# A quartered scale row beside the first projection, banded pooling matrices, masks loaded later

### Which function is being tuned?

```python
cond = jax.nn.silu(c)
for i in range(DEPTH):
    mod = cond @ mod_w[i] + mod_b[i]                 # 2048 x 6144
    shift, scale, gate = jnp.split(mod, 3, axis=-1)
    h = rms_norm(x, norm_g[i]) * (1.0 + scale[:, None, :]) + shift[:, None, :]
    out = pool_branch(h, ...) if i == 0 else dsa_branch(h, ...)
    x = x + gate[:, None, :] * out

def pool_branch(h, w_in, w_grp, layer_scale, w_out):
    v, gate = jnp.split(h @ w_in, 2, axis=-1)
    # per group of 512 columns: mean over the last 2, 4, 8, 16 positions, minus v; then a 512 x 512 matrix
    mixed = jnp.concatenate(outs, axis=-1) * layer_scale
    return (mixed * jax.nn.silu(gate)) @ w_out
```

### What was edited?

The scale row of the first norm comes in four quarters of 512 columns, 32 pieces of 512 KB through eight slots (six for the last quarter), with two chunks of the first block of `pool_v` queued behind the last two pieces of each quarter. After quarter q is multiplied, its columns are made, four feature tiles of the norm are scaled and split, and TensorE runs two chunks; the pieces of the next quarter stand between chunks 0 and 1, 2 and 3, 4 and 5. x is loaded first on SyncE's queue, in two halves; the small vectors go out from GpSimd. The rotary angles are computed between quarters 0 and 1 on VectorE. The rides begin four chunks later and end in `group`, the first eight TensorE pieces of the second scale row move from `group` to `pool_gate` and `pool_out`, and the shift of the norm is added later in `group`. The pooling matrices come as bands of 128 and 272 columns, packed (400 columns for each window where there were 512), and the masks and the matrix for running sums (512 columns) are loaded where the residual is stored, behind `pool_out`.

```diff
...
-C_ID, C_TRI, C_CUM, C_ONE, C_FRQ = 0, 128, 512, 640, 768
+M0 = 32
+C_ID, C_ONE, C_FRQ = 0, 128, 256
-C_ALL = C_STK + 8
+C_TRI = C_STK + 8
+C_CUM = C_TRI + CAUS
+C_ALL = C_CUM + P
+BAND = P + max(WINDOWS)
...
     v, gate = first["pool_v"], first["pool_gate"]
-    at = [v + c for c in range(4, 32) for _ in range(2 if c in (11, 17, 23, 28) else 1)]
+    at = [v + c for c in range(8, 36) for _ in range(2 if c in (11, 17, 23, 28) else 1)]
     at += [gate + i * 9 // 8 for i in range(32)]
     at += [gate + 36 + i * 27 // 32 for i in range(32)]
-    return at, [first["group"] + i for i in range(8)] + [gate + 1 + i * 60 // 24 for i in range(24)]
+    return at, [gate + 1 + i * 60 // 32 for i in range(32)]
...
     for q in range(32):
-        if q < 4:
-            g = group + 4 + q
-        elif PE_PREV[q] is None:
-            g = group + RAW + (4 if PE_SLOT[q] < 2 else 5)
+        if PE_PREV[q] is None:
+            g = group + RAW + (4 if PE_SLOT[q] < 2 else 7)
+            if PE_SLOT[q] >= 4:
+                g = PHASES["pool_out"][0] * CPB + RAW + 1
         else:
             g = PE_CHUNK[PE_PREV[q]] + RAW + 3
-            if PE_SLOT[q] >= 4 and PE_PREV[q] < 4:
-                g = PHASES["pool_out"][0] * CPB + RAW + 1
         at.append(max(g, at[-1]) if at else g)
 PE_ISSUE = _pe_issue()
+M_SLOT = [m % 8 if m < 24 else (m - 24) % 6 for m in range(M0)]
+M_PREV = [max((p for p in range(m) if M_SLOT[p] == M_SLOT[m]), default=None) for m in range(M0)]
+M_LAP = [sum(M_SLOT[p] == M_SLOT[m] for p in range(m)) for m in range(M0)]
 RIDE_UNIT = (0, 2, 3)
...
-        amat = T[:, 2, 0:4 * NT * S].rearrange("p (g u t) -> p g u t", g=4, u=NT)
-        mod_raw = T[:, 1:3, :].rearrange("p a (s n) -> p (a s) n", n=D)
+        amat = T[:, 2, 0:4 * (P + BAND)].rearrange("p (g t) -> p g t", g=4)
+        mod_raw = [T[:, 1 + s // 4, s % 4 * 1024:s % 4 * 1024 + 1024] for s in range(8)]
+        q_raw = probs_t[:].rearrange("p a n -> p (a n)")
...
             sp.dma_start(csil[:], c[0].rearrange("(p k) -> p k", k=KC)).then_inc(c_landed, 16)
-            for k in range(KC):
-                if k >= 4:
-                    sp.wait_ge(mod_taken, k - 3)
-                sp.dma_start(mod_raw[:, k % 4, :], mws[0][:, 1, k, :]).then_inc(mod_landed[k % 4], 16)
+            for t, arrived in enumerate((x_landed, x_second)):
+                sp.dma_start(T0[:, t, :], x[0, t * P:(t + 1) * P, :]).then_inc(arrived, 16)
+            for m in range(M0):
+                if M_PREV[m] is not None:
+                    sp.wait_ge(mod_taken, M_PREV[m] + 1)
+                i, col, slot = m % 8, m // 8 * NBLK, M_SLOT[m]
+                sp.dma_start(mod_raw[slot].rearrange("p (k n) -> p k n", k=2), mws[0][:, 1, 2 * i:2 * i + 2, col:col + NBLK]
+                             ).then_inc(mod_landed[slot], 16)
+                if i >= 6:
+                    load(SOURCES["pool_v"], 0, m // 8 * 2 + i - 6, 0, first=True)
...
                         g = (B0 + b) * CPB + j
-                        load(SOURCES[name], b, j, B0 + b, first=g < RAW)
+                        if g >= RAW:
+                            load(SOURCES[name], b, j, B0 + b)
                         for q in range(len(RIDE_CHUNK)):
-                            if g == (RAW - 1, RAW - 1, RAW + 2, RAW + 4)[q] if q < 4 else g == RIDE_CHUNK[q - 4] + RAW:
+                            if g == RAW - 1 + q if q < 4 else g == RIDE_CHUNK[q - 4] + RAW:
                                 ride_first(q)
...
+            for v, row, n, src in (
+                (0, 0, 16, norm_g[0]), (0, 16, 16, norm_g[1]), (0, 32, 16, pool_scale[0]),
+                (0, 48, 16, norm_mix_pre_2[0]), (0, 64, 16, norm_ffn_pre_2[0]), (0, 80, 16, conv_b_2[0]),
+                (0, 96, 8, mlstm_norm_2[0]), (1, 0, 16, conv_w_2[0, 0]), (1, 16, 16, conv_w_2[0, 1]),
+                (1, 32, 16, conv_w_2[0, 2]), (1, 48, 16, conv_w_2[0, 3]), (1, 64, 16, mod_b[0, D:2 * D]),
+                (1, 80, 16, mod_b[1, D:2 * D]),
+            ):
+                pool.dma_start(stage[row:row + n, v, 0:P], src.rearrange("(r n) -> r n", n=P)).then_inc(vec_landed, 16)
             clear(2)
-            pool.wait_ge(mod_taken, KC)
+            pool.wait_ge(mod_taken, 24)
+            clear(0)
+            pool.wait_ge(mod_taken, M0)
             pool.dma_start(amat[:], windows).then_inc(amat_landed, 16)
-            clear(0)
-            pool.wait_ge(mod_taken, KC + PE_LAST + 1)
+            pool.wait_ge(mod_taken, M0 + PE_LAST + 1)
             clear(3)
             pool.wait_ge(combined, 4)
+            pool.dma_start(con[:, C_TRI:C_ALL], consts[:, C_TRI:C_ALL]).then_inc(masks_landed, 16)
             pool.dma_start(tokens(resid[0]), T0[:]).then_inc(res_stored, 16)
...
-            act.dma_start(con[:], consts).then_inc(con_landed, 16)
-            act.dma_start(T0[:], x[0].rearrange("(t p) n -> p t n", p=P)).then_inc(x_landed, 16)
+            act.dma_start(con[:, 0:C_TRI], consts[:, 0:C_TRI]).then_inc(con_landed, 16)
             nc.scalar.activation(csil[:], csil[:], ACT.Silu).then_inc(csil_ready, 1)
-            for v, row, n, src in (
...
-            ):
-                act.dma_start(stage[row:row + n, v, 0:P], src.rearrange("(r n) -> r n", n=P)).then_inc(vec_landed, 16)
+            for t, arrived in enumerate((x_landed, x_second)):
+                act.wait_ge(arrived, 16)
+                square(t, T0[:, t, :], ms[:, t:t + 1], xb_lo[:, 0:8, :].rearrange("p f t -> p (f t)"))
+            root(0, NT, summed=False)
             with nc.allow_non_contiguous_dma(reason="a position to a partition"):
-            act.wait_ge(x_landed, 16)
-            for t in range(NT):
-                square(t, T0[:, t, :], ms[:, t:t + 1], xb_lo[:, 0:8, :].rearrange("p f t -> p (f t)"))
-            root(0, NT, summed=False)
+            hi(0, 0)
+            def norm0(g):
+                act.wait_ge(q_scl, g + 1)
+                split_job(JOBS["norm0"] + g, SPLITS["norm0"] + g, XA, g, job_bank(g), scl[:, 0, :], g == 0)
+            norm0(0)
+            hi(0, 1)
+            hi(0, 2)
+            norm0(1)
             act.wait_ge(sin_in, 1)
             nc.scalar.activation(rot[:], rot[:], ACT.Sin).then_inc(rot_ready, 1)
-            hi(0, 0)
-            def norm0(g):
-                act.wait_ge(scl_ready, 1)
-                split_job(JOBS["norm0"] + g, SPLITS["norm0"] + g, XA, g, job_bank(g), scl[:, 0, :], g == 0)
-            def norm0_start():
-                norm0(0)
-                hi(0, 1)
-                norm0(1)
-                hi(0, 2)
...
-            phase("pool_v", pool_v, pool_job, first={2: norm0_start, 3: lambda: norm0(2), 5: lambda: norm0(3)})
+            phase("pool_v", pool_v, pool_job, first={4: lambda: norm0(2), 6: lambda: norm0(3)})
             def mixed(g):
-                act.wait_ge(mod_taken, KC + (2 if g < 2 else 4))
                 evac(T1[:, :, g * NBLK:g * NBLK + NBLK], A0 + g, B0 * CPB + 2 * g + 2)
...
                     mixed((o - 5) // 2)
-                if o >= 6 and o < 10:
-                    shift0(o - 6)
+                if o >= 9:
+                    shift0(o - 9)
             mixed(3)
+            shift0(2)
+            shift0(3)
...
-            scale_rows(0, 3, KC)
+            def quarter_scale(q):
+                bank, part = 3 - q % 2, slice(4 * q, 4 * q + 4)
+                dve.wait_ge(mod_taken, 8 * q + 8)
+                nc.vector.tensor_copy(q_raw[:, q * P:q * P + P], ps[:, bank, 0:P]).then_inc(q_rows, 1)
+                dve.wait_ge(q_sum, q + 1)
+                step(tt(scl[:, 0, part], ps[:, bank, S:S + 4], MODB[0][:, part], ALU.add))
+                step(tt(scl[:, 0, part], scl[:, 0, part], G0[:, part], ALU.mult))
+                dve.sem_inc(q_scl, 1)
+                norm0_low(q)
             lo(0, 0)
-            scale(0, 1, ps[:, 2, 0:KC], G0)
-            norm0_low(0)
+            quarter_scale(0)
             lo(0, 1)
-            norm0_low(1)
+            rotary_angles()
+            rotary_turns(cos, 0.25)
+            rotary_last()
             lo(0, 2)
+            quarter_scale(1)
             B0 = PHASES["pool_v"][0]
                 first_blk(B0 + b, {6: lambda: low_job(SPLITS["pool_v"] + b - 1, XB, b - 1, 4)} if b else
-                          {3: lambda: norm0_low(2), 5: lambda: norm0_low(3)})
+                          {4: lambda: quarter_scale(2), 6: lambda: quarter_scale(3)})
             def first_shift():
-                dve.wait_ge(mod_sum, 2)
+                dve.wait_ge(mod_sum, 1)
                 step(nc.vector.tensor_copy(vec3[:, 0:KC], ps[:, 6, 0:KC]))
...
             first_blk(PHASES["group"][0], {
-                4: shift_rows, 5: shift0_start, 6: lambda: shift0_next(0),
-                7: lambda: shift0_next(1), 8: lambda: shift0_next(2), 9: lambda: shift0_next(3)})
+                4: lambda: low_job(SPLITS["pool_v"] + 3, XB, 3, 4), 7: shift_rows, 8: shift0_start,
+                9: lambda: shift0_next(0), 10: lambda: shift0_next(1)})
```

(102 more changed lines are left out.)

### What did one profiled run look like?

One profiled execution on the slowest core, in us unless ns is written; L12 is line 12 of the kernel. 1 busy time (PEld: TensorE's weight loads), 2 busy tenths in 40 slices (PEclk: granted clock), 3 DMA queues, 4 the chain that ended last, 5 costly groups with the idle time before them and its releaser, 6 DMA issues.

```text
span 2355.6 us, 29822 instructions
## 1 busy us (share of the span) xinstructions
PE 2308.8 (98%) x10718; PEld 1870.5 (79%) x10718; DVE 1531.8 (65%) x1864; ACT 1134.6 (48%) x1371; POOL 298.3 (13%) x597
## 2 busy tenths in 40 slices
PE   6999999999999999999999999999999999999998
PEld 1877777888788878888888888888788888888886
DVE  2988888666797566775765444665665565565566
ACT  2444444454444456545455444454554444444444
POOL 0000000033300003200031000210221121121120
PEclk9999999999999999999999999999999999999999
DMA  9999997567698547756465766665676666666663
GB/s 393 398 373 378 378 397 253 186 194 215 216 391 268 166 150 235 232 179 187 140 203 167 240 192 193 212 199 169 213 216 204 201 212 196 207 213 195 209 209 112
DMA packets 263659, 547.14 MB, mean 232 GB/s; under 512 B 30188, under 2 KB 30452, under 8 KB 259576
## 3 DMA queue, kind: packets, MB, share of 16 engines
q1 hardware_dynamic: 241520, 510.40, 65.8%
q0 software_dynamic: 20368, 32.58, 4.2%
q10 hardware_dynamic: 1656, 2.66, 0.3%
HBM read 520.36 MB, written 6.30 MB: 224 GB/s over the span
## 4 chain that ended last, share of the span: by engine, by line
PE 79%; issue 10%; DVE 4%; DMA 3%; ACT 2%; POOL 1%; ACTq 0%; DVEq 0%; POOLq 0%
PE ps L2120 25%; PE ps L2122 25%; PE ps L2121 25%; POOL T L500 1%; DVE w_lo L1179 1%; DMA ifb<-in_f_bias 1%; PE ps L2204 1%; PE ps L2238 1%; DMA T<-T 1%; DMA T<-in_final_g 1%; ACT w_hi L569 0%; DMA wide<-gate_row 0%; PE ps L2308 0%; PE ps L2398 0%; PE ps L2421 0%
## 5 line engine op out<-in xcount | busy, mean ns | idle before, releaser
L1179 DVE TENSOR_TENSOR w_lo<-raw,w_hi 128x1024 fp32r<-128x1024 f32 x784 | 945.2, 1216 | 562.2 <-ACT w_hi L569 547.9
L569 ACT CAST w_hi<-raw 128x1024 fp32r<-128x1024 f32 x784 | 815.0, 1046 | 851.3 <-PE ps L2122 801.7
L2120 PE MATMUL ps<-w_hi,xa_hi 128*128 128x512 f32 x2176 | 854.3, 393 | 6.0 <-DVE w_lo L1179 4.9
L2122 PE MATMUL ps<-w_hi,xa_lo 128*128 128x512 f32 x2176 | 847.3, 389 | 0.0
L2121 PE MATMUL ps<-w_lo,xa_hi 128*128 128x512 f32 x2176 | 846.9, 389 | 0.0
L2120 PEld LDWEIGHTS ps<-w_hi,xa_hi 128*128 128x128 f32 x2176 | 408.5, 188 | 101.0 <-issue 9.7
L2122 PEld LDWEIGHTS ps<-w_hi,xa_lo 128*128 128x128 f32 x2176 | 408.5, 188 | 85.3
L2121 PEld LDWEIGHTS ps<-w_lo,xa_hi 128*128 128x128 f32 x2176 | 408.6, 188 | 83.0
L500 POOL DMA_DIRECT2D T<-T x576 | 283.0, 499 | 1170.1 <-DVE T L1279 1018.3
L2120 PE MATMUL ps<-w_hi,xb_hi 128*128 128x512 f32 x928 | 364.3, 393 | 2.2 <-DVE w_lo L1179 1.8
L2122 PE MATMUL ps<-w_hi,xb_lo 128*128 128x512 f32 x928 | 361.3, 389 | 0.0
(11 more groups left out here) (271 smaller groups left out, 998.2 us busy)
## 6 DMA issues: line engine op xcount, KB each, us to landing
raw<-in_w_in SPq DMA_DIRECT2D x176, 512.0 KB, 4.2
T<-in_mod_w SPq DMA_DIRECT2D x160, 512.0 KB, 7.4
raw<-in_attn_w_in SPq DMA_DIRECT2D x144, 512.0 KB, 4.7
raw<-in_w_up SPq DMA_DIRECT2D x128, 512.0 KB, 4.3
raw<-in_w_down SPq DMA_DIRECT2D x128, 512.0 KB, 4.7
raw<-in_pool_w_in SPq DMA_DIRECT2D x64, 512.0 KB, 7.9
T<-T POOLq DMA_DIRECT2D x576, 32.0 KB, 3.9
T<-in_mod_w SPq DMA_DIRECT2D x16, 1024.0 KB, 8.7
```

The source lines that it names most:

```text
L569: nc.scalar.copy(w_hi[:, o % SPL, :, 0:cols], raw[:, o % RAW, :, 0:cols]).then_inc(hi_ready, 1)
L1179: tt(w_lo[:, o % SPL, :, part], raw[:, o % RAW, :, part], w_hi[:, o % SPL, :, part].bitcast(F32), ALU.subtract).then_inc(lo_ready, 1)
L2120: mm(dst, x_hi, h, start=first and k == 0, stop=False)
L2122: ins = mm(dst, x_lo, h, start=False, stop=last and k == KPC - 1)
```

### How fast was the old version?

| what | before |
|---|---|
| median of three runs | 2355.32 us |
| profiled execution, its own time | 2357.51 us |
| its span in the trace | 2355.6 us |
| TensorE busy | 2308.8 us (98%) |
| VectorE busy | 1531.8 us (65%) |
| ScalarE busy | 1134.6 us (48%) |
| GpSimd busy | 298.3 us (13%) |
| moved by DMA | 547.14 MB, mean 232 GB/s |

### What was expected?

TensorE was taken to set the pace in the layer, the transfers before the seventh chunk. That chunk 7.5 to 8.5 us sooner, less 1.5 us for the later shift, gave 7 us saved: 2348.5 us, range 2340 to 2356.

### Faster or slower?

About level: a run takes 0.33% more time than it did.

The changed kernel takes 2364.14 us (median of six runs, 2363.59 to 2365.18) against 2355.76 us (six runs, 2354.95 to 2358.79) beside it: 1.0033 times the kernel before, 95% interval 1.0023 to 1.0043. It is slower, by 8.4 us. The profiled execution took 2364.3 us, its span is 2362.5 us.

A forecast was written before the change was run, and what follows sets the result against it.

The forecast's parts named there:

- The seventh chunk begins at 68 to 69, 7.5 to 8.5 us sooner: First block of the pooling layer: six chunks run while the scale row arrives, so the seventh begins sooner than about 76.4.
- The rotary angles hold the second quarter back, by 3 us: VectorE between two quarters: angles wait for the bias, landing near 38 us, delaying the second quarter and last transfers about 3 us.
- The later shift costs 1.5 us: Group stretch: the shift of the norm now ends closer to the gate projection and costs 1.5 us there.
- The masks and bands save 0.6 MB, 1.4 us of transfer, which TensorE does not see: Transfers of pooling matrices and masks: 0.6 MB less, 1.4 us of transfer, with no gain for TensorE.
- The rival: Later projections: transfers cannot follow eight moved pieces (10.5 us); the 7 us and 3 more are lost, 2358 us; slower 0.11.

The follow-up runs named there:

- the run with short pieces: The kernel before, its whole scale row loaded in 512 KB transfers of 512 columns of two rows instead of whole rows of 2048 columns; 2366.13 us in one run.

### Why was the prediction wrong?

It forecast 2348.5 us, 7 us faster; the kernel became 8.4 us slower. The lead of 8 us that the start was to bring did not come: 0.2 us of it reached the group matrices. The main cause of the slowdown is that the transfers are the limit in the output projection, and the change left more bytes to be carried there: TensorE lost 3.8 us in it, of 7.0 us in the layer. With 3.7 MB of late transfers taken out of the changed kernel (one gate row is then incomplete), and every instruction kept, it lost nothing there: the last chunk began 4.1 us sooner and the kernel took 2360.5 us. With the old plan of the second scale row's pieces put back it lost 1.3 us there, and the kernel took 2360.9; and that plan's change alone, in the kernel before, cost 3.2 us (2359.9 against 2356.7).

- **"The seventh chunk begins at 68 to 69, 7.5 to 8.5 us sooner": this term failed, by seven.** It began at 75.34, 1.1 us sooner, and of that 0.2 was left at the group matrices. The prediction counted 22.9 MB ahead of it at about 395 GB/s, 58 us, then 3 us of delay, and 7 us behind the last piece of the row. The last piece landed at 67.8 us; what follows it took 7.5 us, as forecast. So the transfers were late, and for a reason the sum did not have: it let them run at the old rate from the first moment and without a pause. Measured against 395 GB/s (an estimate: the length of a stretch times the missing share of the rate), 3.2 us were lost in the first 20 us (331 GB/s), 0.9 us from 20 to 49 us (383 GB/s, where the kernel before had 408 with its longer pieces), and 4.7 us in two pauses, from 49 to 55 and from 59 to 64 us (309 and 128 GB/s). In the pauses the queue waits for TensorE to take earlier pieces, 8.2 us at the longest. With eight slots for the last quarter, where the changed kernel has six, the second pause vanished, but TensorE still waited until 65.5 us for the last piece, and ran the seventh chunk at the lower clock; 1.8 us came back at the end of the layer.
- **The rotary angles hold the second quarter back, by 3 us: wrong.** The bias landed in 9.8 us instead of 26.48; the angles ran from 29.8 to 36.2 us without a wait, and the quarter's last piece landed at 37.5.
- **The later shift costs 1.5 us: mis-sized.** TensorE was idle for 2.5 us there (1.66 behind an evacuation on ScalarE, 0.83 behind a low part on VectorE, which adds the shift between them), where the kernel before had no idle time. With the pieces moved alone, and the shift where it was, TensorE was idle for 0.2 us there.
- **"The masks and bands save 0.6 MB, 1.4 us of transfer, which TensorE does not see": not tested by itself.** The bands are 128 and 144 columns, 272 together for each window, not 128 and 272: the matrices are 544 KB instead of 1024, so 0.49 MB are saved, and 0.26 MB of masks come later. Behind the pooling layer both kernels take 1973.5 us.
- **The rival came true in its mechanism, not in its size.** The prediction named it in its sentence on the other side: eight pieces moved out of the stretch with room give back the 7 us and 3 more, 2358 us. That prices the move at 10 us; alone, it cost 3.2. The kernel still ended beyond 2358 us, since the 7 us were not there to be given back. What failed was to call this unlikely, and to sum up waits of TensorE only. The trace before already had transfers busy for 1.04 of the time at 398 GB/s, and in the rows that the prediction used the one stretch below that was where the change takes transfers away. (The trace has another, 362 GB/s from 260 to 280 us; there the changed kernel runs at 398.) Up to 200 us the changed kernel carries 71.7 MB where the one before carries 76.6 (GB/s of the stretches times their length, summed). Most of the 4.9 MB, 3.3, is missing by 80 us, through the start; 1.5 more go missing from 160 to 200 us, through the move. 0.75 MB of it is what the bands save and the masks put off, and the other 4.1 MB are 10 us at 398 GB/s. TensorE paid 3.8 us of that debt in the output projection, where VectorE waited 12.3 us for late row pieces (6.0 in the kernel before). How much of the 3.8 the start causes and how much the move was not told apart: the move alone makes 2.1, and with the move undone 1.3 remain.

So the 7.0 us at the last chunk are 3.2 lost before the output projection and 3.8 lost in it. The 3.2 are the 2.5 us of idle time, and 0.9 that the moved pieces lose alone as well, less the lead of 0.2.

The Trainium skill, in Perfetto Trace Analysis, DMA Optimizations, says that larger transfers use the memory's bandwidth better, and that going from 2 KB to 4 or 8 KB can raise the throughput much. The traces here agree on the direction, and the gain is small: from 34 to 38 us the row came at 416 GB/s in transfers of 1 MB with 8 KB for a partition in one piece, and at 387 and 390 GB/s in transfers of 512 KB with 2 KB in one piece.

### What carries over to other kernels?

Where TensorE is never idle and the transfers are full too, keep a balance of bytes beside the sum of waits: count what has been carried at the end of each stage, before and after. A lead of TensorE is worth little if the bytes did not come sooner (here 1.1 us at the seventh chunk, 0.2 at the group matrices), and a stretch in which the transfers have room is the place to load ahead, not to empty. Splitting a load to begin sooner cost twice here, through shorter pieces (383 instead of 408 GB/s from 20 to 49 us) and through slots that come free only in the order of the work (pauses of 4.7 us, the estimate above); count both before the gain.

### What was not expected of the hardware?

A busy share of the transfers says little of their rate: shares of 1.02 and 1.05 carried 416 and 390 GB/s from 34 to 38 us, with the same row of the same matrix in long and in short pieces, and in a pause of the run with short pieces a share of 0.74 carried 121 GB/s. TensorE's granted clock fell to its lower level (1.2 of 2.4 GHz, 0.50 in the rows) behind the waits for late pieces: from 68 to 70 us in the changed kernel, after it had worked 0.82 us of the 4 us from 64 on, and the products of the next chunk stood 0.43 us apart instead of 0.23. An interleaved start pays for its waits a second time in this way: with eight slots the seventh chunk took 4.46 us instead of 2.7.
